# Routing taken from the sum with x, router weights stationary in four column groups, and two moved waits, in a hybrid decoder step on one core

**Profile.** How to read it: one execution, slowest core, us unless ns; L and a number is a source line. 1 busy time by engine, 2 the same in 40 slices (tenths; PEclk the granted TensorE clock), 3 DMA queues, 4 the chain that set the end, 5 groups by cost and what they waited for, 6 DMA issues and landing times. The chain is left out here.

```text
span 1925.9 us, 26143 instructions
## 1 busy us (share of the span) xinstructions
PE 1616.4 (84%) x8320; PEld 1274.7 (66%) x8320; DVE 1171.8 (61%) x1667; ACT 811.3 (42%) x1000; POOL 253.0 (13%) x347
## 2 busy tenths in 40 slices
PE   3799999989869878998225599649999999999998
PEld 2799997555567755665102477547887787787785
DVE  5234332654335646655895633638788888788888
ACT  4223221443435434322102422306676676567575
POOL 1100003434020045552510000010000000000000
PEclk9899999999967689999656699659999999999999
DMA  5854459999135388884000663127998898899897
GB/s 160 213 151 140 138 137 160 174 149 164 20 78 174 107 164 197 184 184 88 6 4 0 176 219 131 55 109 272 340 373 301 331 372 307 317 358 328 317 375 251
DMA packets 325411, 371.76 MB, mean 193 GB/s; under 512 B 193845, under 2 KB 227922, under 8 KB 314850
## 3 DMA queue, kind: packets, MB, share of 16 engines
q1 hardware_dynamic: 309650, 327.71, 56.0%
q0 software_dynamic: 14544, 43.01, 9.8%
q10 hardware_dynamic: 1152, 0.26, 0.1%
HBM read 362.84 MB, written 19.47 MB: 199 GB/s over the span
## 5 line engine op out<-in xcount | busy, mean ns | idle before, releaser
L154 DVE TENSOR_TENSOR w_low<-w_raw,w_high 128x2048 fp32r<-128x2048 f32 x212 | 484.9, 2291 | 142.5 <-ACT w_high L150 141.4
L150 ACT CAST w_high<-w_raw 128x2048 fp32r<-128x2048 f32 x212 | 404.3, 1911 | 230.5 <-PE ex_A L161 95.0
L159 PE MATMUL ex_A<-w_high,ex_XT_high 128*128 128x512 f32 x512 | 205.1, 401 | 0.0
L160 PE MATMUL ex_A<-w_low,ex_XT_high 128*128 128x512 f32 x512 | 203.6, 398 | 0.0
L161 PE MATMUL ex_A<-w_high,ex_XT 128*128 128x512 f32 x512 | 203.6, 398 | 0.0
L159 PE MATMUL proj_acc<-w_in_high,hT_high 128*128 128x296 f32 x448 | 135.3, 302 | 14.8 <-DVE w_in_low L154 14.8
L446 POOL DMA_DIRECT2D cmp_pages<-in_cache_kv_cmp x128 | 87.3, 686 | 385.5 <-issue 385.5
L160 PE MATMUL proj_acc<-w_in_low,hT_high 128*128 128x296 f32 x448 | 135.1, 302 | 0.0
L161 PE MATMUL proj_acc<-w_in_high,hT_low 128*128 128x296 f32 x448 | 134.9, 301 | 0.0
L569 PE MATMUL cmp_zps<-cmp_xT,cmp_w1s 128*128 128x512 f32 (+1 forms) x288 | 119.2, 569 | 10.3 <-DVE cmp_xT L623 6.7
L154 DVE TENSOR_TENSOR w_in_low<-w_in_slot,w_in_high 128x1184 fp32r<-128x1184 f32 x56 | 76.5, 1390 | 81.0 <-ACT w_in_high L150 81.0
(11 more groups left out here) (519 smaller groups left out, 2928.0 us busy)
## 6 DMA issues: line engine op xcount, KB each, us to landing
w_raw<-in_expert_w SPq DMA_DIRECT2D x196, 1024.0 KB, 5.3
w_in_slot<-in_w_in SPq DMA_DIRECT2D x56, 592.0 KB, 5.1
cmp_pages<-in_cache_kv_cmp POOLq DMA_DIRECT2D x128, 128.0 KB, 7.7
cmp_pages<-in_cache_kv_cmp SPq DMA_DIRECT2D x128, 128.0 KB, 6.5
w_raw<-in_w_out SPq DMA_DIRECT2D x16, 1024.0 KB, 6.9
sel_k_rows<-in_cache_kv_sel POOLq DMA_DIRECT2D x64, 128.0 KB, 3.6
sel_k_rows<-in_cache_kv_sel SPq DMA_DIRECT2D x64, 128.0 KB, 3.4
sel_v_rows<-in_cache_kv_sel SPq DMA_DIRECT2D x64, 128.0 KB, 3.8
```

Of the source, the lines that this page charges most:

```text
L150: return copy(high.bitcast(F32R), x)
L154: return dve.tensor_tensor(low.bitcast(F32R), x, high, ALU.subtract)
L159: pe.matmul(out, r(a_high), r(b_high), start=start, stop=False)
L160: pe.matmul(out, r(a_high), r(b_low), start=False, stop=False)
```

**Old kernel.**

| | us |
|---|---|
| median of 3 runs (lowest, highest) | 1931.27 (1928.96, 1932.43) |
| the profiled execution | 1927.52 |
| its span | 1925.9 |
| PE / DVE / ACT / POOL busy in it | 1616.4 / 1171.8 / 811.3 / 253.0 |

**Reference program.**

```python
def rms_norm(x, g):
    return x * lax.rsqrt(jnp.mean(x * x, axis=-1, keepdims=True) + EPS) * g

# in s5_mixer
y = gelu(y);  y = y * sigmoid(y @ ssm_glu_w + ssm_glu_b)

# in merge_mixers and decoder_layer
x = x + concat(rms_norm(o_a), rms_norm(o_b), rms_norm(o_c)) @ w_out
x = x + hier_moe(rms_norm(x, norm_ffn))

def hier_moe(h):
    g_logits = h @ router_group_w + router_group_b          # 4 groups
    e_logits = h @ router_expert_w + router_expert_b        # 4 experts in each
    # top-1 group, top-2 experts in it, softmax gates, experts w1, w3, w2
```

**Change tried.** What it does, by place:

1. *Sample attention and S5.* SP's wait for the stores and its eight loads move into the S5 block; DVE waits there for the same semaphore before its first instruction.
2. *S5's end.* DVE gates each piece as its sigmoid comes, squares it and adds the squares up itself; PE needs one matmul with the ones.
3. *Out.* The chunk loop is written out for ACT and DVE. ACT squares a chunk one chunk later, in three small pieces; the last chunk's squares, the root, and the scaling leave the block.
4. *Route.* PE transposes x1 (no norm yet), job order by columns; DVE multiplies the gain in as it leaves PSUM. After each three jobs PE adds four matmuls with router weights stationary (32 columns wide, each in its own column group of PE) and 320 tokens moving; a 0/1 matrix folds the four groups. 1/rms is multiplied on the logits. h2 itself is now made beside this: ACT scales three tiles, POOL multiplies them with the gain, SP stores each.
5. *MoE.* DVE's four low splits of the first weight pieces move from Route to MoE, behind the token numbers. ACT's last two high splits move behind the exponentials.

```diff
@@ phase_sample_attention, sync
-            sp.wait_ge(o_out, 16 * NB + 16)
-            for b in range(NB):
-                sp.dma_start(view(m.proj[...]), dram(io["o_rows"], ...)).then_inc(m.o_back, 16)
@@ phase_s5, sync: the same lines ahead of sp.wait_ge(ends_stored, 3); vector:
+            dve.wait_ge(m.o_out, 16 * NB + 16)
@@ phase_s5, tensor and vector
-            pe.wait_ge(sq_ready, 4)
-            for mo in range(4):
-                mm = pe.matmul(tps[:, 3, :T], m.const("ones"), y[:, mo, :], ...)
+            pe.wait_ge(sq_ready, 1)
+            pe.matmul(tps[:, 3, :T], m.const("ones"), y[:, 0, :], start=True, stop=True)
+                dve.wait_ge(sig, mo + 1)
+                v.link(tt(gated[:, mo, :], yg[:, mo, :], sg[:, mo, :], ALU.mult))
+                v.link(tt(y[:, mo, :], gated[:, mo, :], gated[:, mo, :], ALU.mult))
+                if mo:
+                    v.link(tt(y[:, 0, :], y[:, 0, :], y[:, mo, :], ALU.add))
+            dve.sem_inc(sq_ready, 1)
@@ phase_out, scalar (copy_out), and phase_route, scalar
+                if 2 * i + c:
+                    squares(act, m, 2 * i + c - 1)
+            squares(act, m, 3).then_inc(summed, 1)
+            act.activation(rms[:], tot[:], ACT.Sqrt, bias=m.eps[:], scale=1.0 / D).then_inc(rooted, 1)
+            for t in range(3):
+                act.activation(m.h2[:r, t, :], m.x1[:r, t, :], ACT.Copy, scale=rstd[:r, t:t + 1]).then_inc(scaled, 1)
@@ phase_route, gpsimd
+            pool.wait_ge(gain_in, 16)
+            pool.wait_ge(stored, len(jobs))
+            for t in range(3):
+                pool.wait_ge(scaled, t + 1)
+                pool.tensor_tensor(m.h2[:r, t, :], m.h2[:r, t, :], gain[:r, :], ALU.mult).then_inc(h2_ready, 1)
@@ phase_route, vector
-                dve.tensor_copy(h2T[...], view(tps[:, n % 2, :], ...)).then_inc(stored, 1)
+                tt(h2T[...], view(tps[:, n % 2, :], ...), view(m.feat[:, g0 + k0:], ...), ALU.mult).then_inc(stored, 1)
-            for n in range(RING):
-                split_low(dve, m.low[n][:], m.ring[n][:], m.high[n][:]).then_inc(m.ex_low, 1)
+            dve.tensor_copy(part[:], kps[:, :T]).then_inc(part_ready, 1)
+                    dve.scalar_tensor_tensor(out=out, in0=lps[:r, t, cols], scalar=rstd[:r, t:t + 1], in1=rb[:r, cols], op0=ALU.mult, op1=ALU.add)
@@ phase_moe, vector
             take_ids(0)
+            for n in range(RING):
+                split(0, n)
```

More of the change, by code:

```diff
@@ L364, in stream_split @@
     split(0, 1)
-    with eng.Fori(0, z.pairs - 1) as i:
-        chunk(i, 0)
-        chunk(i, 1)
+    if z.pairs == 2:
+        chunk(0, 0)
+        chunk(0, 1)
+    else:
+        with eng.Fori(0, z.pairs - 1) as i:
+            chunk(i, 0)
+            chunk(i, 1)
     chunk(z.pairs - 1, 0)
@@ L2074, in _ @@
         def _(dve):
-            v = Chain(dve, step)
             def copy_out(i, c):
@@ L2087, in copy_out @@
                 dve.tensor_tensor(x, x, second[:], ALU.add).then_inc(free_v, 1)
-            dve.sem_inc(free_v, 2)
+            dve.memset(m.ffn_ssq[:], 1.0).then_inc(free_v, 2)
             stream_dve(dve, z, copy_out)
[L2091 to L2097, removed]
         @block.scalar
@@ L2104, in copy_out, with squares @@
                 act.copy(second[:], acc[c][2][NTS:, :]).then_inc(free_a, 1)
+                if 2 * i + c:
+                    squares(act, m, 2 * i + c - 1)
             act.sem_inc(free_a, 2)
             stream_act(act, z, copy_out)
[L2108 to L2114, removed]
+def squares(act, m, ch):
+    x = slice(ch * 512, ch * 512 + 512)
+    for t in range(3):
+        r = ROWS[t]
+        last = act.activation(m.h2[:r, t, x], m.x1[:r, t, x], ACT.Square, accum_out=m.ffn_ssq[:r, t, ch:ch + 1])
+    return last
 def phase_route(nc, m, io):
@@ L2148, in _, with logits_of @@
         def _(pe):
-            turn_with_gain_pe(pe, m, lambda t, k: m.h2[:ROWS[t], t, k * P:(k + 1) * P], tps, jobs, lambda e, n: None, turned, stored)
-            pe.wait_ge(m.rt_in, 16 * 7)
+            def logits_of(k0):
+                pe.wait_ge(stored, 3 * (k0 // 4) + 3)
+                for j in range(4):
+                    mm = pe.matmul(kps[32 * j:32 * j + 32, :T], rw[:, k0 + j, :], h2T[:, k0 + j, :], start=(k0 == 0), stop=(k0 == KT - 4))
+                return mm
+            for n, (t, k0) in enumerate(jobs):
+                r = ROWS[t]
+                if n >= 2:
+                    pe.wait_ge(stored, n - 1)
+                for j in range(4):
+                    mm = pe.transpose(tps[:, n % 2, j * P:j * P + r], m.x1[:r, t, (k0 + j) * P:(k0 + j + 1) * P], m.const("ident")[:r, :r])
+                mm.then_inc(turned, 1)
+                if n == 5:
+                    pe.wait_ge(w_ready, 1)
+                if n % 3 == 2 and n > 3:
+                    logits_of(k0 - 4)
+            logits_of(KT - 4).then_inc(part_made, 1)
+            pe.wait_ge(folded, 1)
+            pe.wait_ge(part_ready, 1)
             for t in range(3):
                 r = ROWS[t]
-                pe.wait_ge(stored, 4 * t + 4)
-                for k in range(KT):
-                    mm = pe.matmul(lps[:r, t, :20], h2T[:, k, t * P:t * P + r], rw[:, k, :], start=(k == 0), stop=(k == KT - 1))
-                mm.then_inc(logits, 1)
+                pe.matmul(lps[:r, t, :20], part[:, t * P:t * P + r], fold[:, :20], start=True, stop=True).then_inc(logits, 1)
             pe.wait_ge(oh_ready, 1)
```

80 lines of the change are left out of this document (55 added, 25 removed).

**Estimate beforehand.** PE bounds Out; behind it one chain (norm, transposes, logits, ranking) sets Route's end. 4.0 + 5.7 + 16.2 - 1.5 = 24.4 us takes the median from 1931.27 to 1906.9, range 1896 to 1918.

**After the run.** New time over old: 0.9856, so faster.

| | before | after |
|---|---|---|
| median of 4 runs each (lowest, highest), us | 1931.85 (1928.96, 1936.36) | 1905.01 (1896.67, 1910.89) |
| the profiled execution, us | 1927.52 | 1896.67 |
| PE / DVE / ACT / POOL busy in it, us | 1616.4 / 1171.8 / 811.3 / 253.0 | 1591.4 / 1173.3 / 818.1 / 271.7 |

The ratio is 0.9856, with a 95% interval of 0.9814 to 0.9898.

A forecast was written before the change was run, and what follows sets the result against it.

The forecast's parts named there:

- Sample attention to S5: From ACT's last store to S5's start: without SP's wait S5 starts sooner, gain 4.0 us, between 0 and 4.0.
- What was late next: At S5's start: DVE's new wait for the store, until 919.17, with S5 starting at 919.54; it costs nothing.
- S5's end: Last sigmoid to root: three linked DVE operations, then one matmul of 1.15 us; gain 5.7 us.
- the upper-clock case: Before S5's root: PE, idle for less time, still has the upper clock; gain up to 6.3 us.
- Route: Out's last addition to Route's end: earlier ranking, partly held by POOL's products; ends at 1255.3 against 1271.50, gain 16.2 us.
- three groups of logits: In Route, between the transposes: three groups of four matmuls, 0.8 us each, 2.4 in all, delaying the last job's store.
- the turns in S5: DVE and POOL alternating on two-input SBUF operations in S5: POOL's share 0.48 us per 256 columns, 3.8 for 2048.
- The rival in which DVE is not held up: In Route, only long operations collide, so ranking runs free beside POOL: 8.9 us better, 1898.0; chance 0.18.
- Entry to MoE: DVE's splits against POOL's gather: 1.5 us lost, between 4.5 lost and 2 gained.
- the first turn: At MoE's entry: POOL's one-element product ahead of the gather must wait out DVE's first split, 2.2 us.
- the relief: At MoE's entry: weight pieces no longer load ahead of the gather, giving back up to 4 us of its 8.6.
- the bad end: At MoE's entry: writing the gather's descriptors waits for a turn too, 4.5 us lost.

The follow-up runs named there:

- the early products: Changed kernel with POOL's three products moved ahead, multiplying x1 by the gain beside the transposes, ACT scaling by 1/rms afterwards; 1894.63 us, ratio 0.9786.
- The three landings above: Gather from issue to landing: 8.6 us in the kernel before, 9.9 in the changed kernel, 6.3 with early products and the gather issued ahead of DVE's splits.
- the first two parts alone: Kernel before with only SP's wait and loads moved into S5 and S5's sums of squares on DVE; 1920.21 us, ratio 0.9932.
- six fills: Changed kernel with a block ahead of S5 in which DVE fills a buffer six times while other engines idle; one run, 1917.55 us.
- beside fills: Changed kernel with POOL's three products replaced by nine fills of 128x2048, which read no SBUF (output leaves out the gain); one run, 1896.59 us.
- a product in pieces: Changed kernel with each of POOL's three products cut into eight pieces of 256 columns; 1900.37 us, ratio 0.9864.

**Why the prediction was right, and where it was off.**

**Sample attention to S5**: 4.0 predicted, 4.1 measured. What was late next costs nothing, as costed: S5's first DVE operation stands 1.71 behind the store.

**S5's end**: 5.7 predicted, 6.0 measured. The one matmul took 0.78, the upper-clock case that the prediction named with 6.3.

**Route**: 16.2 predicted, 16.2 measured, and the mechanism with it: POOL's third product ended 25.24 us behind Out's last addition, predicted 25.1, and the chain ran freely from there. That the number is met so closely is luck, because two sizes in it were off and cancelled. The last job was stored 11.7 us behind the addition, predicted 12.7. Most of that is a misreading: the sum puts three groups of logits, 0.8 us each, ahead of it, and only two stand there; the third and the fourth run together behind the last transposes, from 1211.63 for 1.33 us. A product was dearer: 4.48 for 4.0. The Trainium skill, GPSIMD Engine Reference, section 3.1, has 4497 ns for a two-input addition of that length, and the trace agrees with 4.49 to 4.54 for each product; the turns in S5, from which I took 0.48 per 256 columns, gave too little. The rival in which DVE is not held up falls with the rows of 4.54 and 4.42; it is what moving the products bought, 9 us.

**Entry to MoE**: -1.5 predicted, -2.9 measured. The step that was mis-sized is the first turn "less a part of the relief". POOL's gather did wait for a second turn (2.93 for 1.08), which I had as the bad end, and the relief came only to a small part: from the end of POOL's gather row to PE's transposes it is 7.1 us, for 7.6 before. The three landings above suggest why: SP issues its next pieces as soon as the first split ends, at 1247.02, ahead of the row's end at 1249.99. The Trainium skill, SBUF — State Buffer, section "SBUF: two separate sides", warns that while DVE runs an operation in a 2-port mode GpSimd cannot write the descriptors of a DMA that it issues; the gather's 2.93 beside DVE's splits and 1.08 without agree with such a delay, but the splits are subtractions of two tensors, which that warning does not name, so its cause is not shown.

**What was not foreseen**: the 2.6 us at S5's gate and 1.1 us between the root and Out's end, both put at nothing by the prediction. Of the 1.1, most comes with the Out edit: both traces of before have 172.2, the first two parts alone 171.85, and the traces with the Out edit 171.1 to 171.3 (173.1 with six fills); how it does so is not shown. These 3.7 us, less the 1.4 lost at MoE's entry, are most of what puts the gain of 26.8 over the 24.4 that were forecast; that the sum is no further off is luck. Nor was the spread of the changed kernel's runs foreseen, 14 us; in the two traces compared, stages without an edit make it.

**What to carry to other kernels.**

That POOL and DVE are different engines does not make work on POOL free beside a chain on DVE: look whether both read two tensors from SBUF, and put the long POOL operation beside DVE work that reads PSUM, as the early products show. When POOL must issue a gather, keep DVE's long two-input operations and the next bulk loads behind it. Account by stretches between marks, not by spans, where stages without an edit spread by more than the term in question.

**What the runs showed of the hardware.**

- A held operation waits for the end of the instruction, however short it is itself: 48 columns for 4.54 us beside 2048, 0.65 to 0.76 beside 256.
- What is held depends on what POOL does. DVE's two-input comparisons are held beside products (0.2 to 4.5 us) and run free beside fills (0.21). Its operations with a constant are held beside both: up to 1.92 us beside a fill for 0.17 to 0.23 alone, and 0.64 for 0.23 beside a product in pieces.
- DVE multiplications with one input in PSUM, 128x512, ran at the same pace beside a product as without one.
- The gate's matmuls in S5 (32 records) took 8.85 us at a granted clock of 1.00, 10.53 at 0.84 and 11.2 at 0.79. PE had been idle ahead of S5 for 4.32, 9.97 or 15.15 us in the first case, 6.53 in the second and 8.45 in the third.
